# Output projection: last four pieces by token tile, modulation sums between norms and residuals

**Profile.** How to read it: one execution, slowest core, us unless ns; L and a number is a source line. 1 busy time by engine, 2 the same in 40 slices (tenths; PEclk the granted TensorE clock), 3 DMA queues, 4 the chain that set the end, 5 groups by cost and what they waited for, 6 DMA issues and landing times.

```text
span 1702.4 us, 20992 instructions
## 1 busy us (share of the span) xinstructions
PE 1553.0 (91%) x7507; PEld 1097.1 (64%) x7507; DVE 1141.8 (67%) x1148; ACT 693.4 (41%) x639; POOL 260.5 (15%) x306
## 2 busy tenths in 40 slices
PE   4999999999999967999999999999999999988880
PEld 2788888887777736566666656655566656665650
DVE  1888888888777888666655655655565655655546
ACT  3322222222364263455534634634444534534432
POOL 0000000000011403123123113212113212213100
PEclk9999999999999987999999999999999999989895
DMA  8233333234336968999999999999999999999966
GB/s 318 81 99 99 98 93 94 86 89 142 102 115 226 334 238 332 378 421 421 422 421 421 423 421 421 420 421 386 382 421 421 422 421 420 414 421 420 413 268 279
DMA packets 169739, 520.30 MB, mean 306 GB/s; under 512 B 13199, under 2 KB 105375, under 8 KB 118491
## 3 DMA queue, kind: packets, MB, share of 16 engines
q1 hardware_dynamic: 158012, 486.13, 72.7%
q0 software_dynamic: 11680, 33.57, 5.4%
HBM read 508.90 MB, written 18.61 MB: 310 GB/s over the span
## 4 chain that ended last, share of the span: by engine, by line
PE 64%; DMA 17%; DVE 9%; issue 5%; ACT 4%; SPq 1%; POOL 0%; ACTq 0%; POOLq 0%; DVEq 0%
PE ps L1824 23%; DMA craw<-in_w_down_dram 11%; PE ps L1836 10%; PE ps L1668 8%; PE ps L1669 8%; PE ps L1670 8%; ACT csplit L710 2%; DMA ada_ring<-in_ada_w_dram 2%; DMA craw<-in_w_gu_dram 1%; DVE csplit L1155 1%; DMA ada<-in_ada_w_dram 1%; PE ps L1876 1%; PE ps L1886 1%; PE ps L1846 1%; DVE yt L1376 1%
## 5 line engine op out<-in xcount | busy, mean ns | idle before, releaser
L1155 DVE TENSOR_TENSOR csplit<-craw,csplit 128x2048 fp32r<-128x2048 f32 x192 | 440.4, 2295 | 312.0 <-ACT csplit L710 311.9
L1824 PE MATMUL ps<-csplit,xe 128*128 128x512 f32 x2304 | 560.0, 401 | 37.3 <-DVE xe L1254 37.3
L1824 PEld LDWEIGHTS ps<-csplit,xe 128*128 128x128 f32 x2304 | 439.1, 193 | 136.7 <-issue 40.5
L710 ACT ACTIVATE csplit<-craw 128x2048 fp32r<-128x2048 f32 x192 | 367.1, 1914 | 275.9 <-PE ps L1824 119.4
L1668 PE MATMUL ps<-hT,split 128*128 128x512 f32 x576 | 227.2, 394 | 2.6 <-DVE hT L914 2.5
L1669 PE MATMUL ps<-hT,split 128*128 128x512 f32 x576 | 224.8, 390 | 0.0
L1670 PE MATMUL ps<-hT,split 128*128 128x512 f32 x576 | 224.8, 390 | 0.0
L934 DVE SCALAR_TENSOR_TENSOR cv<-v,pcol,cv 128x512 f32<-128x512 f32 x240 | 180.3, 751 | 7.3
L1836 PE MATMUL ps<-craw,xs 128*64 128x512 f32 x832 | 184.3, 595 | 0.0
L1836 PEld LDWEIGHTS ps<-craw,xs 128*64 128x64 f32 x832 | 57.6, 137 | 110.1 <-issue 108.5
L895 DVE TENSOR_TENSOR split<-raw,split 128x1024 fp32r<-128x1024 f32 x104 | 117.8, 1166 | 15.2 <-ACT split L536 15.0
(11 more groups left out here) (328 smaller groups left out, 1597.5 us busy)
## 6 DMA issues: line engine op xcount, KB each, us to landing
craw<-in_w_gu_dram SPq DMA_DIRECT2D x256, 1024.0 KB, 20.0
craw<-in_w_down_dram SPq DMA_DIRECT2D x128, 1024.0 KB, 18.6
raw<-in_w_in_dram SPq DMA_DIRECT2D x72, 512.0 KB, 3.9
ada_ring<-in_ada_w_dram POOLq DMA_DIRECT2D x32, 512.0 KB, 6.0
ada<-in_ada_w_dram SPq DMA_DIRECT2D x8, 1024.0 KB, 13.0
yt<-y_rows SPq DMA_DIRECT2D x8, 1024.0 KB, 12.6
raw<-in_sc_out_dram SPq DMA_DIRECT2D x8, 512.0 KB, 4.9
raw<-in_cf_out_dram SPq DMA_DIRECT2D x8, 512.0 KB, 3.7
```

The source lines that it names most:

```text
L710: act.activation(csplit[q][:, 0, :], craw[slot][:, :], ACT.Copy).then_inc(c_hi, 1)
L1155: dve.tensor_tensor(csplit[q][:, 1, :], craw[slot][:, :], csplit[q][:, 0, :].bitcast(F32), ALU.subtract).then_inc(c_lo, 1)
L1824: last = pe.matmul(ps[:, b, :], stand[:, a, k, :], csplit[q][:, w, col:col + HALF], start=False, stop=(end and a == 1))
```

**Starting point.**

| What | Value |
|---|---|
| Time, median of 3 (lowest to highest) | 1703.72 us (1703.62 to 1704.77) |
| Profiled execution | 1704.25 us, span 1702.4 us |
| TensorE busy | 1553.0 us, 91% of the span |
| VectorE busy | 1141.8 us, 67% |
| ScalarE busy | 693.4 us, 41% |
| GpSimd busy | 260.5 us, 15% |
| HBM | 310 GB/s over the span |
| Mean granted TensorE clock | 0.96 |

**Computes.**

```python
mod = (silu(c) @ ada_w + ada_b)                  # 6 rows of 1024: shift1, scale1, gate1, shift2, scale2, gate2
merged = ...                                     # mixer, 512 tokens x 1024
y = merged @ w_o                                 # the output projection
x = x + gate1 * rms_norm(y, mix_post_g)
h = rms_norm(x, moe_pre_g) * (1.0 + scale2) + shift2
y = moe(h, ...)                                  # router, top 4 of 32 experts
x = x + gate2 * rms_norm(y, moe_post_g)
```

**Change tried.** The projection's first four pieces stay as they are; pieces 4 to 7 are now taken together, tile by tile. The eight sums of modulation row 3 are taken out of the loop of splits and put in pairs between the norms and residuals of the tiles. The load of the gain vectors now waits for fewer sums, and the first expert weights still wait for the count of before.

```diff
-            sp.wait_ge(ada_used, 4 * KC)
+            sp.wait_ge(ada_used, 2 * KC + RING)
             for r, src in enumerate((mix_post_g, moe_pre_g, moe_post_g)):
                 sp.dma_start(gbc[:, r, :], src[0:1, :].broadcast_to((P, D))).then_inc(gbc_full, 16)
+            sp.wait_ge(ada_used, 4 * KC)
             for i in range(4):
                 first_unit(i)
...
             for k in range(KC):
                 if k >= 2:
                     lo(N_F + k, k % RING)
-                for q in range(2):
-                    ada_sum(2 * KC + 2 * k + q)
+                if k < 4:
+                    ada_sum(2 * KC + 2 * k)
+                    ada_sum(2 * KC + 2 * k + 1)
...
+            def row3(part):
+                ada_sum(3 * KC + 2 * part)
+                ada_sum(3 * KC + 2 * part + 1)
+
+            row3(0)
             mean_square(0, 0, 1)
             invert(0, 0, 1)
+            residual(0)
+            row3(1)
             mean_square(0, 1, 2)
-            residual(0)
             invert(0, 1, 2)
+            residual(1)
+            row3(2)
             mean_square(3, 0, 3)
-            residual(1)
+            invert(3, 0, 3)
             mean_square(0, 2, 4)
-            invert(3, 0, 3)
             invert(0, 2, 4)
             residual(2)
+            row3(3)
             mean_square(3, 1, 5)
...
-            for ks in ((0,), (1,), (2,), (3,), (4,), (5,), (6, 7)):
-                pe.wait_ge(w_lo, N_F + ks[-1] + 1 + RING)
-                pe.wait_ge(m_lo, ks[-1] + 1)
+            for ks in ((0,), (1,), (2,), (3,), (4, 5, 6, 7)):
                 for t, k in ((t, k) for t in range(TT) for k in ks):
                     s = k % RING
+                    if t == 0:
+                        pe.wait_ge(w_lo, N_F + k + 1 + RING)
+                        pe.wait_ge(m_lo, k + 1)
```

**Outcome.** The kernel needs nearly the same time, 0.40% more.

| | before | with the change |
|---|---|---|
| Time, median (lowest to highest) | 1703.67 us (1703.25 to 1705.88, 6 runs) | 1711.1 us (1709.73 to 1713.3, 6 runs) |
| Ratio to before, 95% interval | | 1.0040 (1.0029 to 1.0050) |
| Profiled execution, its span | 1704.25, 1702.4 us | 1710.1, 1708.1 us |
| TensorE / VectorE / ScalarE busy | 1553.0 / 1141.8 / 693.4 us | 1559.9 / 1142.6 / 693.3 us |
| Mean granted TensorE clock | 0.96 | 0.955 |

The kernel is 0.4% slower, about 7 us. VectorE's busy time is the same within 1 us, so VectorE lost its time by waiting. TensorE is busy 6.9 us longer. Between the start of the projection and the first expert matmul it runs the same 358 matmuls in 81.1 us instead of 73.9, at a mean granted clock of 0.77 instead of 0.87. The traces do not reach the projection at the same time.

The account below looks back on a forecast made before the run. VectorE was taken to bound the start of the expert stage: from 582.3 us, 22.9 of work plus about 7 of waits end the last residual near 612.3, about 1.2 us gained, so 1702.5 us, range 1699.8 to 1705.2.

Parts of the forecast that it names:

- TensorE is no limit there: Projection before the expert stage: TensorE runs nearly without a gap, eight pieces end near 602.6 us in either order.
- From 582.3 VectorE has to do ... the last residual ends near 612.3: VectorE behind the last split: 22.9 us of work plus about 7 of waits, ending near 612.3 against 613.5 us.
- The step that failed: VectorE's last modulation sum: the DMA wait in front goes away, as loads sharing the queues move; no separate size given.
- All behind it shifts by that: Everything behind the last residual: comes earlier by the same gain, about 1.2 us.
- The rival: Last two modulation loads: colliding expert weights make VectorE wait some 4 us, time 1706 us; chance of slower 0.13.

**Why the prediction was wrong.**

The forecast was 1702.5 us (range 1699.8 to 1705.2), 1.2 us faster; measured were 1711.1 against 1703.67 us, 0.4% slower. The main cause is a load: VectorE reached its product with the gain vectors at 581 us and waited 9.2 us for them, until 590.3, because they were issued at 573.7 to 575.4 us right behind the 2 MB of `x`. With them issued ahead of `x`, and `x` waited for at its first use, that wait was 2.5 us and the changed kernel took 1705.8 us, a ratio of 1.0011 (1.0001 to 1.0021) to the old one instead of 1.0040 (1.0029 to 1.0050). With them loaded 15 us earlier, and `x` again waited for at its first use, it took 1706.7 us (1.0016). With them loaded 15 us earlier but `x` still waited for ahead of the first norm, 5.1 us of waiting were left, now for `x`, and it took 1709.5 us (1.0037).

- **"TensorE is no limit there"**, and when the splits and tiles end: held. The last split was forecast for 25.4 us behind the mixer's last gate product and ended 25.3 behind it. The first tile's square, which can begin when the tile ends, began at 584.1 us, with the tile's end forecast for 585.3.
- **"From 582.3 VectorE has to do ... the last residual ends near 612.3"**: as a length it held, 30 us from the last split on. In the run with the early load and no load wait these were 30.3 us (581.9 to 612.2). In the change they were 28.6 us from the gain product's start (590.26) to the last residual's end (618.90), as the first tile's square and ScalarE's table load were over by the end of the load wait. One term was missing inside it: the second residual's addition took 2.4 us instead of 1.2, beside an addition of GpSimd.
- **The step that failed** is what stood beside this sum: the wait for a load in front of the last modulation sum goes away, "since the vectors and expert weights that shared the queues now come earlier or later". That wait, for modulation weights, did go away. But the sum has no term for the load of the gain vectors themselves. They are said to come earlier, which they did, but by less than they were wanted earlier. In the kernel before, the last of them was issued at 584.3 us, took 11.1 us and landed at about 595.4, just when it was wanted: no slack. The change makes VectorE want it 13.2 us earlier (25.3 us behind the last gate product instead of 38.5), as the last split ends 9.3 us earlier and the two sums behind that split are gone. The load is issued only 7.8 us earlier (19.6 us behind the gate product instead of 27.4), as it comes behind `x` in SyncE's program, and it takes 14.8 us, 3.7 more. These three numbers add up to a wait of 9.1 us; 9.18 were measured. That loads take so long there stood in the trace of before: `x`, issued at 573.4, took 15.7 us.
- **"All behind it shifts by that"**: failed too, in a smaller way. The delay grew from 6.4 us at the last residual to 10.3 at the first expert matmul. The sums of modulation row 3 ended 18 us later (613.6 instead of 595.4), TensorE added them up over the partitions at half clock in 8.1 us instead of 4.2, ScalarE copied the row and made two expert splits before the root that VectorE wanted, and VectorE waited 2.55 us for that root. Putting the two splits later took 2.3 us of that wait out of the trace, but the time only fell to 1710.65 us (1.0034, an interval that overlaps the change's). With the gain vectors ahead of `x` all of this was still there, the 8.1 us and the 2.55 us, at 1705.8 us, so it is not the main cost.
- **The rival**, that the first expert weights start near 593 instead of 583 us and collide with the last two modulation loads: the weights started at 599.5 us instead of 584.8, and the collision did not show. The last two sums, at 610.96 us, start without a wait, and so they do at 604.3 us in the run with the early load. The loss came from another load of the same queue.

What stays open is the last 0.1 to 0.2%. With both waits taken away by the early load, the profiled stretch up to the experts is 0.7 us longer than before, while the medians differ by 2.1 us; that profile is of the fastest of ten executions. The early load has a price of its own in the old order: the kernel before with nothing but that took 1709.4 us (1.0032), as its modulation weights came late. What it costs in the new order was not measured alone. Open, too, is the part of the span behind the first expert matmul. It took 1042.6 us before and 1039.1 with the change, which gave back 3.5 of the 10.3 us, 1.5 of them up to the last expert step and 2.0 behind it. Over all eight traces it lies between 1039.1 and 1044.0 us. The traces do not say why, so a few microseconds won or lost ahead of the experts need not show as many in the kernel's time.

**What to carry to other kernels.**

When work is pulled forward, check each of its inputs against the landing times in the trace: put the time of issue, of landing and of want of every load side by side, and write a term for each into the sum. Here the differences in these times of one load make up the whole wait of 9.2 us. A wait that was free because the engine came late becomes the limit when the engine comes early, and taking one away may only show the next load in the same queue. A load put earlier is not free either; it delays what was on the path behind it.

**What the runs showed of the hardware.**

**A VectorE addition of 1.2 us took 2.4 us beside GpSimd.** The second residual's addition took 2.40 us with the change, and 2.46 with the gain vectors early, while the others took 1.22 or 1.23. VectorE's timeline after the change, 545 to 640 us:

```profile
595.51 1.22 DVE L1120 TENSOR_TENSOR x<-x,ynorm 128x1024 f32<-128x1024 f32 x1
...
601.30 2.40 DVE L1120 TENSOR_TENSOR x<-x,ynorm 128x1024 f32<-128x1024 f32 x1
```

GpSimd's timeline after the change, 555 to 660 us:

```profile
600.28 2.33 POOL L1407 TENSOR_TENSOR rows<-rows,brow 1x1024 f32<-1x1024 f32 x1
```

GpSimd's own addition ended at 602.61, and 1.1 us later VectorE's was done, as if it had begun only then. In the run that puts four sums of row 3 ahead of VectorE's wait for the gain vectors, GpSimd's addition fell into that wait, and all four residual additions took 1.22 or 1.23 us. The Trainium skill, "SBUF — State Buffer", section "SBUF: two separate sides", says that the two engines share one pair of ports as an exclusive lock, also for a VectorE operation with two SBUF inputs against a GpSimd one that reads SBUF; the trace agrees.

**TensorE's clock in a stretch of small work.** The granted clock, after the change, in windows of 4 us from 604 us (columns as named):

```profile
core 0: us, PE busy (x) PEld busy (x) DVE busy (x) ACT busy (x) POOL busy (x), PEclk, DMA share, GB/s
...
604.00:608.00 4.00, 4.00 (x6) 1.32 (x4) 2.70 (x5) 1.25 (x4) 3.94 (x20) 0.60 1.02 425
...
612.00:616.00 4.00, 2.31 (x3) 0.80 (x4) 2.79 (x6) 2.05 (x5) 0.00 (x0) 0.50 1.06 266
```

Two row-sum pieces that took 1.10 us at a granted clock of 1.00 in the kernel before (2.4 GHz) took 2.07 us at 0.50 here (1.2 GHz), after TensorE had been idle for 2.24 us at 600.4 and again for 5.63 us before 613.7. In the window between those shown the granted clock was 0.82, so it fell, rose and fell again. In the kernel before, the idle times ahead of the same pieces were 0.59 and 1.25 us, and the granted clock was 1.00 from 600 to 612 us. The Trainium skill, "TensorE: Matmul & The Clock Gate", section "What's actually happening", gives 1.2 and 2.4 GHz as the two states of this clock gate; durations of 1.10 and 2.07 us agree with that.
